# DeltaNet head stage: the last tap of the q/k/v convolutions taken by ScalarE from the projection's PSUM bank, in place of the first tap taken by GpSimd from SBUF

### Which function is being tuned?

```python
def causal_dwconv(x, buf, w):
    width = w.shape[0]
    L = x.shape[1]
    xp = jnp.concatenate([buf.astype(x.dtype), x], axis=1)
    y = xp[:, 0:L] * w[0]
    for j in range(1, width):
        y = y + xp[:, j:j + L] * w[j]
    return y, xp[:, L:]

proj = h @ w_in                       # (2048, 1024) @ (1024, 10256) for each prompt
qkv_c, new_buf_b = causal_dwconv(qkv, buf_b, conv_b_w)     # width 4, per channel
qkv_c = jax.nn.silu(qkv_c)
q, k, v = jnp.split(qkv_c, [D_K, 2 * D_K], axis=-1)        # 8 heads of 128 channels each
q = l2norm(q); k = l2norm(k)                               # per head
o, S = gated_delta_chunked(q, k, v, beta, g, s0)
```

### What was edited?

The convolution is summed in another order. ScalarE reads each half of the projection's bank twice: once to copy it to `pres[j]` (`ev`), and once more, scaled by the weight of the last tap, straight into `accs` (`w3`). The bank is now held until `w3` has ended. GpSimd's step `t0` is gone; VectorE does the taps 0, 1 and 2 where it did 1, 2 and 3. It takes three steps for each convolution, as before. The next head's projection weights are loaded from another place in GpSimd's list: after the samples' convolution of head h for head h+2, and no longer ahead of the first `t0` of head h for head h+1. `Plan` is given 1.3 us instead of 1.45 us for each tap on VectorE, so that the order of everything in the head stage is made anew.

```diff
-                    yield st("pe", ("proj", u, "pa", j, nb), 0.9, reader=("proj", u, "ev", j, nb))
+                    yield st("pe", ("proj", u, "pa", j, nb), 0.9, reader=("proj", u, "ev" if j == 3 else "w3", j, nb))
...
                     yield st("act", ("proj", u, "ev", j, nb), 0.6, *after, table="silu" if j == 3 else None)
+                    if j < 3:
+                        i = u * 3 + JS.index(j)
+                        yield st("act", ("proj", u, "w3", j, nb), 0.6, ("proj", u, "ev", j, nb), *([("conv", (i - 2) // 3, "silu", JS[(i - 2) % 3])] if i >= 2 else []))
...
-            yield st("pool", ("conv", u, "hl", j), 0.2, *([("conv", u - 1, "t3", j)] if u else []))
-            after = [("proj", u, "ev", j, 1), ("conv", u, "hl", j)]
-            if i >= 2:
-                after.append(("conv", (i - 2) // 3, "silu", JS[(i - 2) % 3]))
-            yield st("pool", ("conv", u, "t0", j), 1.2, *after)
-            for t in range(1, 4):
-                yield st("dve", ("conv", u, f"t{t}", j), 1.45, ("conv", u, f"t{t - 1}", j))
-            after = [("conv", u, "t3", j)]
+            yield st("pool", ("conv", u, "hl", j), 0.2, *([("conv", u - 1, "t2", j)] if u else []))
+            for t in range(3):
+                yield st("dve", ("conv", u, f"t{t}", j), 1.3, ("conv", u, f"t{t - 1}", j) if t else ("proj", u, "w3", j, 1))
+            after = [("conv", u, "t2", j)]
...
-                            if j == JS[0] and u % 2 == 0 and 1 <= h < NH - 1:
-                                load(h + 1)
-                            g_.wait_ge(a_e.sem, a_e.at(u, f"e{j}1"))
...
-                            g_c[j].up(g_.tensor_scalar(out=accs[n % 2], in0=pres[j][:, 0:HW], scalar1=vecs[:, V_CB + ch:V_CB + ch + 1], scalar2=0.0,
-                                                    op0=ALU.mult, op1=ALU.add), u, "t0")
...
                             g_m.up(ins, h, "tp")
+                            if h < NH - 2:
+                                load(h + 2)
...
-                            a_e.up(act.activation(out=pres[j][:, 3 + nb * 512:515 + nb * 512], in_=B[0][:, :], func=AF.Copy), u, f"e{j}{nb}")
+                            if name == "ev":
+                                a_e.up(act.activation(out=pres[j][:, 3 + nb * 512:515 + nb * 512], in_=B[0][:, :], func=AF.Copy), u, f"e{j}{nb}")
+                            else:
+                                n, ch = u * 3 + JS.index(j), j * 8 + h
+                                if nb == 0 and n >= 2:
+                                    before_ = a_c[JS[(n - 2) % 3]]
+                                    act.wait_ge(before_.sem, before_.at((n - 2) // 3, "silu"))
+                                a_e.up(act.activation(out=accs[n % 2][:, nb * 512:(nb + 1) * 512], in_=B[0][:, :], func=AF.Copy,
+                                                      scale=vecs[:, V_CB + 72 + ch:V_CB + 72 + ch + 1]), u, f"w{j}{nb}")
...
-                            if t == 1:
-                                dve.wait_ge(g_c[j].sem, g_c[j].at(u, "t0"))
+                            if t == 0:
+                                dve.wait_ge(a_e.sem, a_e.at(u, f"w{j}1"))
```

More of the change, by code:

```diff
@@ L200, in conv @@
         for u in range(2 * NH):
-            i = u * 3 + JS.index(j)
-            yield st("pool", ("conv", u, "hl", j), 0.2, *([("conv", u - 1, "t3", j)] if u else []))
-            after = [("proj", u, "ev", j, 1), ("conv", u, "hl", j)]
-            if i >= 2:
-                after.append(("conv", (i - 2) // 3, "silu", JS[(i - 2) % 3]))
-            yield st("pool", ("conv", u, "t0", j), 1.2, *after)
-            for t in range(1, 4):
-                yield st("dve", ("conv", u, f"t{t}", j), 1.45, ("conv", u, f"t{t - 1}", j))
-            after = [("conv", u, "t3", j)]
+            yield st("pool", ("conv", u, "hl", j), 0.2, *([("conv", u - 1, "t2", j)] if u else []))
+            for t in range(3):
+                yield st("dve", ("conv", u, f"t{t}", j), 1.3, ("conv", u, f"t{t - 1}", j) if t else ("proj", u, "w3", j, 1))
+            after = [("conv", u, "t2", j)]
             if u >= 3:
@@ L852, in build_nc @@
         p_c = count("p_c", " ".join(f"p{j}{nb}" for j in JS for nb in range(2)))
-        a_e = count("a_e", " ".join(f"e{j}{nb}" for j in JS for nb in range(2)))
-        g_c = [count(f"g_c{j}", "hl t0") for j in range(3)]; d_c = [count(f"d_c{j}", "t1 t2 t3") for j in range(3)]
+        a_e = count("a_e", " ".join(f"e{j}{nb}" + (f" w{j}{nb}" if j < 3 else "") for j in JS for nb in range(2)))
+        g_c = [count(f"g_c{j}", "hl") for j in range(3)]; d_c = [count(f"d_c{j}", "t0 t1 t2") for j in range(3)]
         a_c = [count("a_c0", "silu sqq"), count("a_c1", "silu sqk"), count("a_c2", "silu")]
@@ L943, in bank_empty @@
             if kind == "proj":
-                cnt, at = (a_m, (i // 2, "z")) if name == "se" else (a_e, (i, f"e{more[0]}{more[1]}"))
+                cnt, at = (a_m, (i // 2, "z")) if name == "se" else (a_e, (i, f"{name[0]}{more[0]}{more[1]}"))
             elif kind == "conv":
@@ L1045, in _ @@
                             if u:
-                                g_.wait_ge(d_c[j].sem, d_c[j].at(u - 1, "t3"))
+                                g_.wait_ge(d_c[j].sem, d_c[j].at(u - 1, "t2"))
                             if u % 2:
@@ L1050, in _ @@
                                 g_c[j].up(g_.memset(pre[:, 0:3], 0.0), u, "hl")
-                        elif name == "t0":
-                            j = more[0]
-                            n, ch = u * 3 + JS.index(j), j * 8 + h
-                            if j == JS[0] and u % 2 == 0 and 1 <= h < NH - 1:
-                                load(h + 1)
-                            g_.wait_ge(a_e.sem, a_e.at(u, f"e{j}1"))
[L1057 to L1060, removed]
-                            g_c[j].up(g_.tensor_scalar(out=accs[n % 2], in0=pres[j][:, 0:HW], scalar1=vecs[:, V_CB + ch:V_CB + ch + 1], scalar2=0.0,
-                                                    op0=ALU.mult, op1=ALU.add), u, "t0")
                         else:
@@ L1418, in _ @@
                         if j < 3:
-                            if nb == 0:
+                            if nb == 0 and name == "ev":
                                 act.wait_ge(g_c[j].sem, g_c[j].at(u, "hl"))
@@ L1478, in _ @@
                                 act.wait_ge(p_o.sem, p_o.at((u - 3) * 2 + 1, "ss"))
-                            act.wait_ge(d_c[j].sem, d_c[j].at(u, "t3"))
+                            act.wait_ge(d_c[j].sem, d_c[j].at(u, "t2"))
                             a_c[j].up(act.activation(out=R["qkv"[j]], in_=accs[(u * 3 + JS.index(j)) % 2], func=AF.Silu), u, "silu")
```

### What did one profiled run look like?

The page is one execution under the profiler, slowest core; times in us unless marked ns, Lnnn a source line. Parts: engine busy times, 40 slices in busy tenths (PEclk is TensorE's granted clock), DMA queues, the critical chain, the costliest instruction groups (busy, mean ns, idle before and its releaser), DMA issues. The chain is left out here.

```text
span 1576.5 us, 29312 instructions; the slowest of 8 cores (1557.0 to 1576.5 us)
## 1 busy us (share of the span) xinstructions
PE 1195.9 (76%) x9032; PEld 645.9 (41%) x9032; DVE 813.7 (52%) x1483; ACT 794.8 (50%) x1650; POOL 445.2 (28%) x722
## 2 busy tenths in 40 slices
PE   1322235888888887788798888888887379999997
PEld 1112222444444444445454445545454235444443
DVE  0133352657775675676755747757746211333335
ACT  1044422678767665566756667666545111343343
POOL 1000002333342332352454344524525111111110
PEclk9955557999898898989998889989979589999999
DMA  7622107021021030013032123020306981113113
GB/s 144 114 86 67 55 2 119 8 42 25 15 46 25 15 66 5 21 41 78 17 67 56 58 43 89 7 67 18 85 25 118 184 200 55 42 54 133 54 54 134
DMA packets 59941, 99.81 MB, mean 63 GB/s; under 512 B 13816, under 2 KB 39960, under 8 KB 56208
## 3 DMA queue, kind: packets, MB, share of 16 engines
q0 software_dynamic: 10352, 33.97, 13.6%
q1 hardware_dynamic: 49440, 63.98, 13.1%
HBM read 105.24 MB, written 27.11 MB: 84 GB/s over the span
## 5 line engine op out<-in xcount | busy, mean ns | idle before, releaser
L1244 PE MATMUL ps_B<-sb_hT,sb_wt 128*128 128x512 bf16 x1024 | 278.8, 403 | 24.5 <-DMA sb_wt<-w_head 14.9
L1306 PE MATMUL ps_B<-sb_hT,sb_arena 128*128 128x512 bf16 x1024 | 281.7, 404 | 17.7 <-ACT sb_arena L1470 5.9
L1581 DVE SCALAR_TENSOR_TENSOR sb_arena<-sb_arena,sb_vecs 128x1024 f32<-128x1024 f32 x144 | 202.2, 1405 | 59.3 <-POOL sb_arena L1061 56.3
L1533 ACT ACTIVATE sb_arena<-ps_B 128x256 bf16<-128x256 f32 x224 | 87.6, 394 | 136.5 <-PE ps_B L1353 135.9
L1788 PE MATMUL ps_B<-sb_hT,sb_arena 128*128 128x512 bf16 (+1 forms) x640 | 127.9, 343 | 26.8 <-PEq L962 24.9
L1244 PEld LDWEIGHTS ps_B<-sb_hT,sb_wt 128*128 128x128 bf16 x1024 | 93.3, 102 | 122.5 <-issue 53.9
L1306 PEld LDWEIGHTS ps_B<-sb_hT,sb_arena 128*128 128x128 bf16 x1024 | 93.2, 102 | 112.8 <-issue 45.8
L1840 DVE TENSOR_TENSOR sb_arena<-ps_B,sb_arena 128x512 f32<-128x512 f32 (+1 forms) x66 | 44.8, 678 | 156.4 <-PE ps_B L1788 156.4
L1639 DVE CAST_PREDICATED sb_arena<-sb_mkb,ps_B 128x256 bf16<-128x256 uint16 x160 | 69.1, 432 | 75.3 <-PE ps_B L1363 74.9
L1818 ACT ACTIVATE sb_arena<-ps_B 128x512 bf16<-128x512 f32 (+1 forms) x66 | 38.8, 587 | 128.4 <-PE ps_B L1788 128.3
L681 PE MATMUL ps_B<-sb_ident,sb_arena 128*128 128x128 f32 x128 | 31.1, 424 | 92.6 <-DVE sb_arena L656 92.6
(11 more groups left out here) (287 smaller groups left out, 2509.9 us busy)
## 6 DMA issues: line engine op xcount, KB each, us to landing
sb_arena<-xp SPq DMA_DIRECT2D x32, 512.0 KB, 4.0
sb_wt<-w_head POOLq DMA_DIRECT2D x8, 1024.0 KB, 8.8
sb_arena<-w_bra POOLq DMA_DIRECT2D x32, 256.0 KB, 4.6
S_s<-sb_arena SPq DMA_DIRECT2D x8, 1024.0 KB, 5.1
y_p<-sb_arena SPq DMA_DIRECT2D x16, 512.0 KB, 2.9
sb_wt<-ada_w POOLq DMA_DIRECT2D x6, 1024.0 KB, 12.6
za_scratch<-sb_arena SPq DMA_DIRECT2D x32, 128.0 KB, 2.3
xbs_scratch<-sb_arena SPq DMA_DIRECT2D x32, 128.0 KB, 1.9
```

The source lines that it names most:

```text
L1244: ins = pe.matmul(out=B[0][:, :], lhsT=wt[:, k, j * 128:(j + 1) * 128], rhs=hT[:, k, t0:t0 + 512], start=(k == 0), stop=(k == 7))
L1306: ins = pe.matmul(out=B[1][:, :], lhsT=wA[:, j, k, :], rhs=hT[:, k, t0:t0 + 512], start=(k == 0), stop=(k == 7))
L1533: A.up(act.activation(out=even(z["P"], l), in_=half(X[:, 0:256], l), func=AF.Copy, scale=-1.0), n, name)
L1581: d_c[j].up(dve.scalar_tensor_tensor(out=acc, in0=pres[j][:, t:t + HW], scalar=vecs[:, V_CB + t * 24 + ch:V_CB + t * 24 + ch + 1], in1=acc ...
```

### What were the times without the change?

| what | before |
|---|---|
| time, median of 3 runs | 1629.19 us |
| the 3 runs | 1574.65, 1629.19, 1669.86 us |
| the profiled execution's own time | 1578.21 us |
| span of its slowest core | 1576.5 us |
| spans of its 8 cores | 1557.0 to 1576.5 us |
| TensorE busy | 1195.9 us (76%) |
| VectorE busy | 813.7 us (52%) |
| ScalarE busy | 794.8 us (50%) |
| GpSimd busy | 445.2 us (28%) |

### Did it help?

New time over old: 1.0219, so slower.

The changed kernel takes 1608.96 us (median of 4 runs, 1606.79 to 1610.14). Against the kernel before at 1573.94 and 1574.65 us on the same chip the ratio is 1.0219, with a 95% interval of 1.0194 to 1.0243: about 34 us slower, 2.2%, the lower end of the interval just under 2%. Some executions of these kernels are several per cent longer, with the cores of one die at a lower granted clock (one of 1664.97 us had 0.79 there against 0.87), and all comparisons here leave such long ones out, 1629.19 and 1669.86 us of the table of before among them, so that the kernel before counts as 1572 to 1574 us.

The account below looks back on a forecast made before the run. TensorE's idle time in the head stage was taken as the bound. Gains of 2 to 5 us (fill and drain) and 6 us (VectorE waits), against 6 us of reads, made about -4 us on 1576: 1572 us, range 1542 to 1604.

Parts of the forecast that it names:

- a sum of -4 us: Whole 1576 us span: fill and drain, VectorE waits and ScalarE's added reads together give about -4 us.
- some 15 us either way: Head stage: the rearranged instruction order is the larger unknown, moving the time some 15 us in either direction.
- Where the change acts and what bounds it: Head stage: TensorE, busy 819 of 970 us, keeps its work; time moves only through its 151 us idle.
- It holds bank 0 for 0.6 us longer: Projection's bank in the head stage: each extra ScalarE read keeps it occupied 0.6 us longer.
- A tenth of ScalarE's extra 57.4 us shows, 6 us: ScalarE, head stage: 96 extra reads at 598 ns total 57.4 us; if a tenth shows, 6 us come back.
- ScalarE from 622 to about 680 us: ScalarE's busy time in 970 us of head stage rises from 622 to about 680 us, 70%.
- A tenth of VectorE's 56.3 us of waits for GpSimd's tap, 6 us: VectorE, head stage: its waits were mostly slack; if a tenth held TensorE, another 6 us go.
- 5 us of VectorE at most: VectorE's 144 taps: without GpSimd's tap beside them, at most 5 us of their 18 us excess go.
- The weight load comes at about the same moment: GpSimd's list: the moved projection weight load comes at about the same moment as before; no size given.
- The strongest way to the other side: ScalarE delays inversion and bank; half of 57.4 us becomes TensorE idle, about 1604 us; slower by over 2% had 0.15.

### Why was the prediction wrong?

The forecast was 1572 us, within 2% of before, from a sum of -4 us and an order made anew that was given "some 15 us either way". Measured were 1608.96 us, about 34 us more than before. TensorE's busy time in the head stage grew by 2 us and its idle time by 30.

**The main cause is the order of the head stage's instructions, which the planner made anew around a read that has to wait while it holds the projection's bank.** Two kernels show the order's part by itself. Both make all the second reads, into four bf16 sum buffers, with the same waits on the chip. In the changed kernel's order this takes 1608.35 us, and in the order that the planner makes for four buffers 1581.08 us. So some 26 of the 34 us are the order, and neither the reads nor the buffers. Cutting the read to 16 columns in the changed kernel left 25 of the 34 us in place.

What sets the two orders apart is one dependency. The last tap is read out of the projection's only bank into one of two sum buffers, so that read has to follow the silu of the convolution two before it, and the bank stays full until then. In the trace of the changed kernel a half copied out by 498.2 us is read again only at 522.0 us, and such gaps add up to 229 us of a stage of 1050 us. With four sum buffers the read follows the silu four before it, the gaps fell to 19 us, and the ratio to the kernel before went from 1.0219 to 1.0054. A second pair of orders, made with another duration of VectorE's taps in the planner, went from 1.0130 to 1.0023. That the dependency is what makes the order worse rests on these two pairs, 26 and 17 us. An order made anew without it, for the unchanged work of the kernel before, lost 19 us as well, so the draw of an order can be a part of it.

Point by point:

- *Where the change acts and what bounds it* (the head stage, TensorE, its idle time): right. TensorE's busy time is the same (1195.9 and 1195.5 us) and the tail starts 32 us later. The forecast's 151 us of idle time belong to a stretch of 970 us; the whole stage had 184.
- *"The rearranged order, some 15 us either way"*: this is the step that failed. It was treated as noise around zero, and it cost some 26 us. The size was fair for a mere redraw: the kernel before with another planner number lost 19 us with identical work, and one with an added dependency in the planner lost 2 us. But the change didn't only redraw the order, it restricted it.
- *"It holds bank 0 for 0.6 us longer"*: wrong too, and it is why the order's term was given no sign. The hold was priced as the duration of the read. What the read waits for, the silu two convolutions back, had moved with it from GpSimd, where it held nothing, onto the bank. The nine longest gaps between copy and read were 15 to 30 us. But the hold doesn't cost its own length: with the bank given back right after the copy and the order kept, the kernel took 1610.49 us, no less than before that edit.
- *"A tenth of ScalarE's extra 57.4 us shows, 6 us"*: too low. The reads are 66.3 us (690 ns each), and added to the kernel before in its own order they cost 21 us, a third. In the changed order, cutting them by 38 us gave back 10 us. Where the order was made for them with four buffers, reads and order together cost 3.6 to 8.5 us. So the price of a read hangs on the order around it, and the prices can't simply be added up. The Trainium skill, page "ScalarE: Activation LUTs", section "What ACT_TABLE_LOAD costs", says that each `[128,1]` pointer operand of an activation adds about 93 ns. The trace agrees: 597 ns at the median for the copy without one, 687 ns for the read with a scale pointer.
- *ScalarE from 622 to about 680 us*: too high. Over the whole stage it rose by 39 us, since ten table loads of 1.28 us fell away and reads overlap with the copies ahead of them.
- *"A tenth of VectorE's 56.3 us of waits for GpSimd's tap, 6 us" and "5 us of VectorE at most" from less contention*: neither came. VectorE now waits 50.8 us for ScalarE's read, and its taps are busy for 204.2 us, 202.2 before.
- *The weight load comes at about the same moment*: right as far as the waits show it. The projection waits for weights only once, at its very first matmul (14.4 us, and 14.9 us before), and never for a load that was moved.
- *The strongest way to the other side, 1604 us, through half of ScalarE's extra time*: near in size, wrong in cause, since cutting the reads brought back 10 us only.

What stays open: the same dependency, put into the planner of the kernel before without the reads, cost only 2 us (1.0013). That suggests that it hurts together with the reads on the bank and not by itself, and which other step of the planner's choice makes the difference was not isolated. How long the bank stands full and idle doesn't tell it: 266 us in the kernel before, 257 and 292 us in the two kernels with four buffers, 305 us with the dependency alone, and 343 and 373 us in the two with two buffers, with ratios of 1, 1.0023, 1.0054, 1.0013, 1.0130 and 1.0219. That looks like a trend, but the kernel before in its other order has 295 us and a ratio of 1.0120, and with the reads added in its own order 267 us and 1.0131. In the long gaps TensorE was busy for 74% of the time, against 80% of the stage. And of the 27 and 17 us by which the stage is shorter with four buffers, only 15 and 6 us are less idle time of TensorE; the rest is less busy time for the same matmuls. With two orders tried per kind, some microseconds of each difference can also be the draw.

### What carries over to other kernels?

When a step moves to another engine, move its waits along on paper too, and ask what it now holds while it waits: here a read of 0.7 us that also waits for a buffer held a PSUM bank for up to 30 us. In a kernel whose order is fixed at build time, a dependency acts through the order: freeing the bank or the buffer on the chip alone did nothing (1610.49 and 1608.35 us against 1608.96), and only an order made anew used it (1581.08 us). And an order made anew should be timed with its own control, the old work in a new order, since that alone moved this kernel by up to 1.2%.

### What did the runs show that was not expected?

- The planner's own sum for the head stage had the wrong sign three times: 12 us shorter meant 19 us longer on the chip (before, 1.3 us told for a tap), 13 us shorter meant 2 us longer (before, with the dependency in the planner), and 29 us longer meant 17 us shorter (1608.96 to 1591.70 us; 14 us by the ratios). It had the right sign elsewhere: the changed order came out 11 us longer than that of before, and 7 and 35 us longer with two buffers than with four, where the chip took 26 and 17 us longer.
- The parked bank stands in the plan already. In the planner's modelled times the changed kernel's second reads begin 262 us in all after the end of their copies, and 27 us with four buffers. So the list could have been read for it when the program was built.
- Removing 48 GpSimd operations of 1.28 us did nothing for the sum of VectorE's taps: 1405 ns on average before, 1418 after, and the longest are 3885 and 4626 ns. Both of these ran beside a GpSimd operation of 3.6 us with two inputs. GpSimd's tap could lengthen one too, as in these rows of the kernel before, but other GpSimd operations fell beside the taps when it was gone.

```profile
571.87 1.12 POOL L1061 TENSOR_SCALAR sb_arena<-sb_arena,sb_vecs 128x1024 f32<-128x1024 f32 x1 [1.30 <-ACT sb_arena L1480]
...
571.95 2.11 DVE L1581 SCALAR_TENSOR_TENSOR sb_arena<-sb_arena,sb_vecs 128x1024 f32<-128x1024 f32 x1
```

The Trainium skill, page "GPSIMD Engine Reference", section "Key points", says that the two engines share SBUF interfaces and that VectorE's instructions with two SBUF inputs contend. The long taps agree with that; no run here isolates it.
